# Layer-norm inverse root as one power on GpSimd instead of a logarithm and an exponential on ScalarE

## What was changed

The two ScalarE functions per norm, the logarithm with epsilon as bias and the exponential with scale -0.5, go, and with them a one-element logarithm ahead of the last norm. In their place GpSimd raises the whole tile to the power -0.5, reading the exponent as a 128 x 1 constant broadcast along the tile. Epsilon is added in the last of the seven sums of squares instead: 8 x 1e-5 on each of 128 partitions, which the product with ones and the scale of 1/1024 make 1e-5. The places of all other instructions in the engines' sequences are planned as before.

```diff
@@ scalar_program, squares(num)
-                    if num == LASTNORM and j == 5:
-                        act(warm[:, 0:1], epsc[:, 0:1], AF.Ln)
@@ scalar_program, norm(num)
                 act(rq, bank("on", num, 0)[:, 0:n], AF.Square, scale=1.0 / D).then_inc(*log.sig("msq", num))
-                yield t + 2.0
-                a.wait_ge("var", num)
-                act(rq, rq, AF.Ln, bias=epsc[:, 0:1], scale=1.0).then_inc(*log.sig("ln", num))
-                a.wait_ge("ln", num)
-                act(rq, rq, AF.Exp, bias=0.0, scale=-0.5).then_inc(*log.sig("rstd", num))
@@ vector_program, channel_sums(num)
-                        tt(sq if j == 7 else rq[:, 0:n], rq[:, 0:n], seg("sq", num, j)[:, 0:n], ALU.add).then_inc(*log.sig("rqv", num, j))
+                        if j == 7:
+                            stt(sq, rq[:, 0:n], 8.0 * EPS, seg("sq", num, j)[:, 0:n], ALU.add, ALU.add).then_inc(*log.sig("rqv", num, j))
+                        else:
+                            tt(rq[:, 0:n], rq[:, 0:n], seg("sq", num, j)[:, 0:n], ALU.add).then_inc(*log.sig("rqv", num, j))
@@ gpsimd_program
+            def norm_power(num):
+                n = norm_span(num)[5] - norm_span(num)[4]
+                rq = norm_bufs(num)[1][:, 0:n]
+                yield norm_time(num) + 2.0
+                g.wait_ge("mhalf")
+                g.wait_ge("var", num)
+                g.e.tensor_tensor(out=rq, in0=rq, in1=mhalf[:, 0:1].broadcast_to([128, n]), op=ALU.pow).then_inc(*log.sig("rstd", num))
...
+            chains += [norm_power(num) for num in range(24)]
```

## The program it belongs to

```python
def layer_norm(x, g, b):
    mu = jnp.mean(xf, axis=-1, keepdims=True)
    var = jnp.mean(jnp.square(xf - mu), axis=-1, keepdims=True)
    y = (xf - mu) * lax.rsqrt(var + LN_EPS)
    return y * g + b

for l in range(DEPTH):            # DEPTH = 2, D_MODEL = 1024, SEQ = 4096, BATCH = 4
    h = x * (1.0 + sc1) + sh1
    z = h @ w_in[l] + b_in[l]
    ...                           # three mixers, gated and merged
    x = layer_norm(ALPHA * x + gt1 * (merged @ w_o[l]), ln1_g[l], ln1_b[l])
    h = x * (1.0 + sc2) + sh2
    up_a, up_g = jnp.split(h @ w_up[l] + b_up[l], 2, axis=-1)
    f = gelu(causal_dwconv(up_a, conv_ffn[l]) + conv_ffn_b[l]) * up_g
    x = layer_norm(ALPHA * x + gt2 * (f @ w_down[l]), ln2_g[l], ln2_b[l])
```

## Baseline

| | before |
|---|---|
| time, median of 3 runs | 2466.06 us (2441.97 to 2467.08) |
| the profiled execution | 2442.23 us, span of its slowest core 2439.9 us |
| TensorE matmul (PE) busy | 2357.9 us, 97% of the span |
| VectorE (DVE) busy | 1830.3 us, 75% |
| ScalarE (ACT) busy | 1249.2 us, 51% |
| GpSimd (POOL) busy | 190.9 us, 8% |
| chain that ended last | PE 90%, DVE 3%, ACT 3%, issue 2% |
| granted TensorE clock, by core | 0.995 to 0.997 |
| ScalarE table loads | 33, 42.3 us in all |
| PE waits of over 2 us | ACT hT 30.4 us and DMA wsl 15.3 us (one each), DVE big 12.2 us in 10 |

### Its profile

The page is one execution under the profiler, slowest core; times in us unless marked ns, Lnnn a source line. Parts: engine busy times, 40 slices in busy tenths (PEclk is TensorE's granted clock), DMA queues, the critical chain, the costliest instruction groups (busy, mean ns, idle before and its releaser), DMA issues.

```text
span 2439.9 us, 49191 instructions; the slowest of 8 cores (2434.5 to 2439.9 us)
## 1 busy us (share of the span) xinstructions
PE 2357.9 (97%) x15840; PEld 1531.2 (63%) x15840; DVE 1830.3 (75%) x3732; ACT 1249.2 (51%) x2301; POOL 190.9 (8%) x357
## 2 busy tenths in 40 slices
PE   2999999999999999999999999999999999999997
PEld 1566666666666666666665666666666566666664
DVE  4787869987787877986678755887667875598756
ACT  1334346883434354886533334588534334468843
POOL 0110000000011000010001001000000100100000
PEclk9999999999999999999999999999999999999998
DMA  9747974673637884575494536345316254644413
GB/s 248 146 85 144 210 152 79 141 155 78 104 53 144 177 193 79 97 138 116 96 178 103 91 70 104 62 75 90 62 27 104 49 91 78 105 76 78 73 19 71
DMA packets 79722, 258.67 MB, mean 106 GB/s; under 512 B 9072, under 2 KB 21360, under 8 KB 79472
## 3 DMA queue, kind: packets, MB, share of 16 engines
q0 software_dynamic: 45792, 166.22, 42.7%
q1 hardware_dynamic: 33680, 89.31, 12.4%
HBM read 409.05 MB, written 12.65 MB: 173 GB/s over the span
## 4 chain that ended last, share of the span: by engine, by line
PE 90%; DVE 3%; ACT 3%; issue 2%; DMA 1%; SPq 1%; DVEq 0%; ACTq 0%
PE PS L508 90%; DVE segs L1028 1%; DMA xT<-xs 1%; ACT segs L787 1%; SPq L1576 1%; ACT L787 1%; DVE xT L1025 0%; DVE xT L1028 0%; ACT lns L787 0%; ACT hT L787 0%; DVE lns L1025 0%; DVE lns L1028 0%; DVE big L1028 0%; DVE big L1025 0%; DVEq L293 0%
## 5 line engine op out<-in xcount | busy, mean ns | idle before, releaser
L508 PE MATMUL PS<-hT,wsl 128*128 128x362 bf16 (+9 forms) x9312 | 1450.5, 311 | 50.4 <-ACT hT L787 32.2
L508 PEld LDWEIGHTS PS<-hT,wsl 128*128 128x128 bf16 x9312 | 904.1, 98 | 520.0 <-issue 56.5
L508 PE MATMUL PS<-big,wsl 128*128 128x298 bf16 (+6 forms) x3264 | 520.6, 311 | 0.0
L508 PEld LDWEIGHTS PS<-big,wsl 128*128 128x128 bf16 x3264 | 319.2, 98 | 163.7
L1028 DVE SCALAR_TENSOR_TENSOR segs<-segs,vecs_s 128x362 f32<-128x362 f32 (+5 forms) x528 | 305.5, 579 | 37.1 <-ACT segs L787 2.1
L787 ACT ACTIVATE segs<-PS,vecs_s 128x364 f32<-128x364 f32 (+14 forms) x456 | 248.4, 545 | 161.4 <-PE PS L508 126.0
L1028 DVE SCALAR_TENSOR_TENSOR big<-PS,vecs_s,segs 128x362 bf16<-128x362 f32 (+13 forms) x444 | 252.9, 577 | 94.3 <-PE PS L508 81.2
L787 ACT ACTIVATE segs<-segs,vecs_s 128x298 f32<-128x298 f32 (+5 forms) x528 | 294.8, 579 | 44.9 <-DVE segs L1028 21.6
L787 ACT ACTIVATE segs<-PS,hb 128x362 f32<-128x362 f32 (+6 forms) x288 | 156.8, 551 | 304.9 <-PE PS L508 271.2
L1505 POOL DMA_DIRECT2D wsl<-wstream x266 | 143.4, 540 | 1745.6 <-PE PS L508 1652.3
L1028 DVE SCALAR_TENSOR_TENSOR segs<-segs,PS 128x362 f32<-128x362 f32 (+6 forms) x192 | 98.3, 516 | 145.8 <-PE PS L508 124.6
(11 more groups left out here) (98 smaller groups left out, 1622.5 us busy)
## 6 DMA issues: line engine op xcount, KB each, us to landing
wsl<-wstream POOLq DMA_DIRECT2D x266, 512.0 KB, 7.9
rows<-wada SPq DMA_DIRECT2D x83, 512.0 KB, 6.1
rows<-wstream POOLq DMA_DIRECT2D x46, 512.0 KB, 7.6
big<-wada SPq DMA_DIRECT2D x13, 512.0 KB, 13.7
rows<-xs SPq DMA_DIRECT2D x8, 576.0 KB, 4.0
folded<-wsl SPq DMA_DIRECT2D x8, 512.0 KB, 6.6
wsl<-folded SPq DMA_DIRECT2D x8, 512.0 KB, 3.2
xT<-xs SPq DMA_DIRECT2D x2, 1448.0 KB, 31.8
```

Source lines behind the costliest of these rows:

```text
L508: return p.e.matmul(out, lhsT, rhs, start=start, stop=stop)
```

## A guess before measuring

TensorE, its matmuls busy for 97% of the span, was taken to bound the kernel. From 2442 us, 15 lost in the norms and 6 at the end, less 5 gained, gave 2458; it predicted 2460 us, range 2436 to 2580.

## Timing with the edit

Slower: a run takes 47.7% more time than it did.

The changed kernel took 3655.49 us (median of 6 runs, 3624.8 to 3719.44) where the kernel before took 2454.01 us (2439.87 to 2467.08) beside it. The ratio is 1.4771, with a 95% interval of 1.4669 to 1.4872: 48% slower. The rows are of core 0 unless said otherwise, which was not on that die (span 3622.4 us; the same core took 2434.5 us before).

A forecast was written before the change was run, and what follows sets the result against it.

The forecast's parts named there:

- The price of a column: GpSimd's power in each norm: some 27 ns per further column, a twentieth of 551 ns, so 10 us for 362 columns.
- bad case: Power at 50 ns a column or more: 18 us per tile, 8 us of stall beyond the banks, near 2570 us.
- The free PSUM banks: While VectorE stands still 5 us per norm, TensorE runs on over eight banks: under 1 us lost per norm, 15 in all.
- VectorE's slack: In the first norm, between the variance's end at 373.50 and the inverse-root multiplication at 378.58, 5 us are free.
- ScalarE's relief: Two functions and up to two table loads of 1.28 us go from each of 24 norms: 3 to 8 us gained.
- The end of the kernel: In the last norm nothing hides the power: 9 us on 315 columns adds 6 us.

## Review

### Why the prediction was wrong

The forecast was 2460 us (2436 to 2580); the kernel takes 3625 us, 48% over the kernel before.

The main cause: GpSimd's power costs 162 ns a column, 56.3 us per norm on average, and VectorE, which executes in order, stands still at the multiplication by its result for 1213 us in 24 norms; TensorE stops with it. With a multiplication by a constant in the power's place on GpSimd, all else equal, the kernel took 2432.19 us, 0.6% less than before. With no power, but VectorE kept busy for 49 us per norm at the same place, it took 3600 us.

- **The price of a column was mis-sized, and this is the step that failed most.** The prediction took the 551 ns of the one-column power as mostly fixed and gave a further column a twentieth of it, 27 ns, in its bad case 50 ns. Measured are 162 ns: six times as much. One column's 551 ns bounded the price from above at 551 ns and from below not at all, and a tile has some 350 columns. At the upper bound a tile would have been some 190 us. A range of 2436 to 2580 us was not supported by that row. That the 551 ns are mostly fixed cost did come true, about 390 ns of them if the one column costs 162 ns.
- **The free PSUM banks were too small a cushion.** These are the buffers that TensorE's products go to. The prediction let TensorE run on for about as long as a 10 us power holds up VectorE, so that under 1 us per norm is lost, 15 us in all. With a power of 10.3 us (60 columns of each tile, a multiplication on the rest) the kernel took 2546 us, 114 us more than with the multiplication alone. On core 0 VectorE waited 147 us for these powers and TensorE's waits grew by 77 us. In 8 of the 24 norms TensorE lost nearly all that VectorE did, 56.1 of 57.2 us, and in the others it mostly ran on. In the first norm of the changed kernel TensorE stopped 2.5 us after VectorE, because its next operand was `big`, which VectorE itself writes. The profile of the kernel before had already shown it: TensorE's wait of 1.15 us in the first norm is a wait for `big`, not for a bank.
- **VectorE's slack was right.** About 5 us were read from the first norm; with the power on 60 columns, on 111 and on the whole tile, GpSimd's work per norm less VectorE's wait for it is 5.3, 5.6 and 5.8 us.
- **ScalarE's relief was right in kind and too small.** Forecast were 3 to 8 us from two functions and their table loads gone from each norm; the run with the multiplication gained 0.6% (0.4 to 0.8%), 10 to 20 us. The table loads went from 33 to 2.
- **The end of the kernel was right in kind.** The prediction let all of the last power beyond some 3 us of products add to the time, 6 us for a power of 9 us. The last power took 50.96 us, and VectorE waited 47.8 us for it.
- **A way that the prediction did not name:** weight loads stand behind the power in GpSimd's sequence. With ScalarE's logarithm and exponential kept and the power's result unused, the kernel took 3116 us, 27% over before, and TensorE waited 526 us for weights, where it had waited 15. In the changed kernel TensorE waits 96 us for them; as the kernel that only keeps VectorE busy took 3600 us with all loads in time, late loads explain at most some 40 us of the 3625. The Trainium skill, page "GPSIMD Engine Reference", section "4. When to use GPSIMD", says that the descriptors of DMAs issued through GpSimd are generated by two of its own cores; the trace agrees as far as order goes, since in that run no load was issued between 438 and 494 us, while two powers ran.
- **The clock** was not in the sum. In the first norm of the changed kernel TensorE stood idle from 381 to 438 us; its granted clock fell from 1.00 to 0.50 (1.2 of 2.4 GHz) and was still 0.50 up to 441 us. Over the span TensorE's matmul time grew by 55 us (2411.1 against 2355.9). That the lower clock after the stops makes all of it is argued, not shown.

### What to carry to other kernels

The time of one column bounds the price of a further column only from above: before an operation goes from one column to a whole tile, measure it at two widths, above all for a function that GpSimd computes. When an in-order engine waits for a result, follow what the others read from that engine next; free banks are of use only while no operand is missing. A long instruction on an engine that also issues loads holds them up even if nobody wants its result.

### What the runs showed of the hardware that was not expected

- GpSimd's power takes 161 to 162 ns a column of 128 f32 values on tiles of 298 to 382 columns (48.1 to 61.8 us). Narrow ones cost a little more a column: 10.3 us for 60 columns and 18.4 us for 111. A tile of variances took no longer than a single constant: 58.5 us for 362 columns of the one and 2 x 29.3 us for 2 x 181 of the other. A multiplication on the same tiles took 1.18 us on average, 48 times less.
- By the Trainium skill, page "GPSIMD Engine Reference", section "3.1 Elementwise — side-by-side cycle accounting", an addition of 2048 columns takes 4497 ns, so 2.2 ns a column, as an estimate. The multiplication here is of that order: 1.18 us for 348 columns on average is 3.4 ns a column, all fixed cost included. For the power the rows above decide.
